# A hybrid decoder layer on eight cores: the sample group's state update by VectorE, weights cast in DRAM during block 0, uneven turns, and the delta-rule norm by token tiles

**Profile.** The page is one execution under the profiler, slowest core; times in us unless marked ns, Lnnn a source line. Parts: engine busy times, 40 slices in busy tenths (PEclk is TensorE's granted clock), DMA queues, the critical chain, the costliest instruction groups (busy, mean ns, idle before and its releaser), DMA issues.

```text
span 3238.5 us, 58131 instructions; the slowest of 8 cores (3190.3 to 3238.5 us)
## 1 busy us (share of the span) xinstructions
PE 2227.2 (69%) x19321; PEld 1794.4 (55%) x19321; DVE 1736.7 (54%) x3534; ACT 1385.8 (43%) x3047; POOL 219.0 (7%) x319
## 2 busy tenths in 40 slices
PE   1566688766655877676777678767876686668682
PEld 1444566555544656565565557555755575557572
DVE  1233455555524655666666566665666566666420
ACT  0233344335513455445534553465346544644220
POOL 2111001101111000000000000000000001000000
PEclk9877566688877989798988898888988898889796
DMA  8998434469897643576366526762666266626369
GB/s 120 189 209 170 126 103 137 105 210 210 149 207 180 195 146 118 192 230 207 95 201 223 195 92 212 221 203 79 207 213 217 78 212 205 225 76 220 129 164 73
DMA packets 292334, 546.03 MB, mean 169 GB/s; under 512 B 47744, under 2 KB 176208, under 8 KB 292032
## 3 DMA queue, kind: packets, MB, share of 16 engines
q1 hardware_dynamic: 163376, 399.35, 39.4%
q0 software_dynamic: 128672, 142.97, 23.4%
HBM read 516.09 MB, written 77.93 MB: 183 GB/s over the span
## 4 chain that ended last, share of the span: by engine, by line
PE 42%; DVE 20%; DMA 13%; issue 11%; ACT 10%; SPq 2%; DVEq 1%; ACTq 0%; POOL 0%; POOLq 0%
PE PS L386 20%; PE PS L395 5%; DMA wslot<-w_in 4%; PE PS L1971 3%; DVE tmpA_p L1246 2%; DMA scr<-wslot 2%; DMA wslot<-scr 2%; DMA wslot<-w_up 2%; PE PS L758 2%; PE PS L752 2%; DVE hnT_p L370 1%; ACT xn_p L346 1%; PE PS L735 1%; DMA wslot<-w_down 1%; PE PS L1507 1%
## 5 line engine op out<-in xcount | busy, mean ns | idle before, releaser
L386 PE MATMUL PS<-hnT_p,wslot 128*128 128x256 bf16 x7424 | 961.9, 290 | 146.4 <-DMA wslot<-w_in 51.5
L386 PEld LDWEIGHTS PS<-hnT_p,wslot 128*128 128x128 bf16 x7424 | 749.9, 104 | 296.7 <-issue 168.5
L1246 DVE SCALAR_TENSOR_TENSOR tmpA_p<-CIN_p,cw,tmpA_p 128x256 f32<-128x256 f32 x576 | 279.0, 484 | 61.7 <-DVE tmpA_p L1246 1.4
L1971 PE MATMUL PS<-wslot,FA_p 128*128 128x256 bf16 x1408 | 170.5, 280 | 65.5 <-DMA wslot<-scr 36.7
L1971 PEld LDWEIGHTS PS<-wslot,FA_p 128*128 128x128 bf16 x1408 | 139.2, 100 | 88.1 <-issue 69.4
L2080 DVE TENSOR_TENSOR FA_p<-tmpA_p,PS 128x256 bf16<-128x256 f32 x176 | 73.4, 420 | 210.1 <-PE PS L386 149.3
L1507 PE MATMUL PS<-WA_p,WB_p 128*128 128x128 bf16 (+1 forms) x512 | 106.3, 265 | 80.7 <-ACT WA_p L1612 35.6
L378 PE MATMUL PS<-ident_b,xn_p 128*128 128x128 bf16 x400 | 39.8, 276 | 153.5 <-DVE xn_p L361 153.2
L1243 DVE TENSOR_SCALAR tmpA_p<-CIN_p,cw 128x256 f32<-128x256 f32 x192 | 68.1, 355 | 140.9 <-ACT CIN_p L1195 138.4
L2056 DVE TENSOR_TENSOR XF_p<-XF_p,PS 128x256 f32<-128x256 f32 x128 | 53.7, 419 | 164.0 <-PE PS L1971 139.3
L395 PE MATMUL PS<-wslot,FA_p 128*128 128x256 bf16 x1024 | 129.6, 279 | 12.7 <-DVE FA_p L1857 11.1
(11 more groups left out here) (427 smaller groups left out, 4730.1 us busy)
## 6 DMA issues: line engine op xcount, KB each, us to landing
wslot<-scr SPq DMA_DIRECT2D x606, 512.0 KB, 4.7
scr<-wslot SPq DMA_DIRECT2D x90, 512.0 KB, 8.0
wslot<-w_in POOLq DMA_DIRECT2D x36, 512.0 KB, 24.0
XF_p<-cmk POOLq DMA_DIRECT2D x16, 1024.0 KB, 7.1
wslot<-scr SPq DMA_DIRECT2D x28, 384.0 KB, 5.1
ORX_p<-xp POOLq DMA_DIRECT2D x8, 1024.0 KB, 6.8
FA_p<-sret POOLq DMA_DIRECT2D x16, 512.0 KB, 5.4
XF_p<-sgdn POOLq DMA_DIRECT2D x16, 512.0 KB, 5.1
```

Of the source, the lines that this page charges most:

```text
L386: ins = E.e.matmul(pb(b, ntok), lhsT=wv(t, k, ncols, j * 128, 128), rhs=src[:, k * ntok:(k + 1) * ntok], start=(k == 0), stop=(k == nk - 1))
L1246: E.e.scalar_tensor_tensor(out=CACC[r][:], in0=CIN[cc % 8][:, i:i + TB], scalar=cw[:, i * 24 + cc:i * 24 + cc + 1], in1=CACC[r][:], op0=AL ...
L1971: ins = E.e.matmul(pb(b, WC)[0:P.tw, :], lhsT=P.FA[:, kk * P.tb + tau * P.tw: kk * P.tb + (tau + 1) * P.tw], rhs=wv(tiles[g][1], k, WC, 0, ...
```

**Timings so far.**

- median of 3 runs: 3254.11 us
- profiled execution: its own time: 3239.99 us
- its span on the slowest core (core 1): 3238.5 us
- spans of the eight cores: 3190.3 to 3238.5 us
- granted TensorE clock of the cores, mean: 0.825 to 0.844 of full speed
- TensorE matmul / VectorE / ScalarE busy: 2227.2 / 1736.7 / 1385.8 us
- 350 to 400 us (inside block 0's mixers): TensorE busy, granted clock, DMA share: 38.92 us, 0.57, 0.41
- 900 to 1000 us (inside block 1's mixers): TensorE busy, granted clock, DMA share: 58.01 us, 0.79, 1.16

**Computes.**

```python
def layer(x, s_ret, s_gdn, conv_buf, mk, mv, ...):
    # retention:    S = gamma * S + k^T v ;  o = q S
    # gated delta:  S = e^g (I - beta k k^T) S + beta k v^T ;  o = q^T S
    y, s_ret, s_gdn, conv_buf = mixer_block(rmsnorm(x, norm_mix_g), s_ret, s_gdn, conv_buf, ...)
    x = x + y
    x = x + cross_attn(rmsnorm(x, norm_x_g), mk, mv, w_xq, w_xo)
    x = x + swiglu(rmsnorm(x, norm_ffn_g), w_gate, w_up, w_down)

# in mixer_block:
    proj = (h @ w_in).astype(f32)                      # 1024 -> 9232
    o_r, s_ret_new = retention_chunked(rq, rk, rv, s_ret)
    o_g, s_gdn_new = gated_delta_chunked(gq, gk, gv, beta, g, s_gdn)
    o_g = rmsnorm(o_g, gdn_norm_g) * jax.nn.silu(z)    # the "delta-rule norm", over the 128 values of a head
    merged = jax.nn.sigmoid(ga) * y_a + jax.nn.sigmoid(gb) * (o_g @ w_branch_b)
    return merged @ w_out, s_ret_new, s_gdn_new, conv_new
```

**Modification.** Four things are changed at once.

1. Sample states. Before, TensorE makes both outer products from f32 operands (row masks made by ScalarE, products of 16 rows into PSUM), and VectorE adds them to the decayed state. After, TensorE only spreads a row over all partitions: v is held as three bf16 parts stacked on partitions 0, 32 and 64, and a matmul with a 0/1 column broadcast to 128 columns gives v on every partition; for the delta rule the same PSUM region also gets minus k times the state, from an f32 column broadcast. ScalarE multiplies the state by its decay in place, and VectorE does `psum * k + state`. The buffers for states become three; SyncE issues the loads as well as the stores.
2. Weights. The 8 branch tiles and the first 24 post tiles (`PRE`) are cast from DRAM to DRAM by GpSimd's queue during block 0's mixers, two after each sample. Their first use becomes a load from scratch.
3. Turns. From block 1 on, the fill makes one step a turn instead of two during the first tile's recurrence and the last tile's chain.
4. The delta-rule norm (`rn`) is taken per 128-token tile instead of per half of the heads, and the first tile's runs beside the last tile's recurrence.

At the start, GpSimd makes its constants ahead of its first six casts, and SyncE issues the memory rows ahead of the constants.

```diff
-def merge_with(fill, *gens):
+def merge_with(fill, n, *gens):
 ...
-        next(fill, None)
+        for _ in range(n - 1):
+            next(fill, None)
 ...
+        branch_at = 12 + NW_PROJ + 1
+        PRE = plan[branch_at:branch_at + NW_BRANCH] + [k for k in plan[branch_at + NW_BRANCH + NW_PROJ:] if first_use[k] > branch_at + NW_BRANCH][:2 * NS - NW_BRANCH]
+
+        def pool_precast(E, key):
+            n, (W, r0, nk, c0, ncols) = PRE.index(key), key
+            src = WD[W][r0:r0 + nk * 128, c0:c0 + ncols].rearrange("(k p) c -> p k c", p=128)
+            E.e.dma_start(out=scratch[key].rearrange("p (k c) -> p k c", c=ncols), in_=src).then_inc(*K.to(f"w_pre{n // 4}", n, 16))
 ...
+        def dve_split(E, name, n, x, hi, mid, lo):   # x -> three bf16 parts, five operations
 ...
         def pe_smix(E):
 ...
-                    for h in range(GH):
-                        ins = E.e.matmul(PS[:, bu * 512 + h * 128: bu * 512 + (h + 1) * 128], lhsT=QKk[:, h * 128:(h + 1) * 128], rhs=Rr[:, h * 128:(h + 1) * 128],
-                                         start=True, stop=True)
-                    ins.then_inc(*K.to("s_u", b))
 ...
+                    for n in range(2):
+                        ins = E.e.matmul(pb(ba + n), lhsT=one_of(b), rhs=V3[:, n * 512:(n + 1) * 512], start=True, stop=True)
+                    ins.then_inc(*K.to("s_a", b))
 ...
+                    for h in range(GH):
+                        o = PS[:, bk * 512 + h * 128: bk * 512 + (h + 1) * 128]
+                        E.e.matmul(o, lhsT=kTs[:, h * NS + b:h * NS + b + 1].to_broadcast([128, 128]), rhs=SGin[b % 3][:, h * 128:(h + 1) * 128], start=True, stop=False)
+                        ins = E.e.matmul(o, lhsT=one_of(b), rhs=BV3[:, h * 128:(h + 1) * 128], start=False, stop=True)
+                    ins.then_inc(*K.to("s_k", b))
 ...
         def dve_smix(E):
 ...
+                        E.e.scalar_tensor_tensor(out=S[:, sl], in0=PS[:, ba * 512 + h * 256: ba * 512 + (h + 1) * 256], scalar=kTr[:, h * NS + b:h * NS + b + 1], in1=S[:, sl],
+                                                 op0=ALU.mult, op1=ALU.add).then_inc(*K.to("s_sr", (b, h)))
 ...
+                        E.e.scalar_tensor_tensor(out=S[:, sl], in0=PS[:, bk * 512 + h * 128: bk * 512 + (h + 1) * 128], scalar=kTg[:, h * NS + b:h * NS + b + 1], in1=S[:, sl],
+                                                 op0=ALU.mult, op1=ALU.add).then_inc(*K.to("s_sg", (b, h)))
 ...
+        def act_smix(E):
 ...
+                    for h in range(RH):
+                        sl = slice(h * 256, (h + 1) * 256)
+                        E.e.activation(out=S[:, sl], in_=S[:, sl], func=AF.Copy, scale=float(_GAM[h])).then_inc(*K.to("s_srp", (b, h)))
 ...
+                    for h in range(GH):
+                        sl = slice(h * 128, (h + 1) * 128)
+                        E.e.activation(out=S[:, sl], in_=S[:, sl], func=AF.Copy, scale=EGB[:, b * 8 + h:b * 8 + h + 1]).then_inc(*K.to("s_sgp", (b, h)))
 ...
         def mixers(E, blk, ret, setup, chain, rec, gn, rn, post, snorm):
 ...
-            r = ret(E, blk)
-            merge_with(post, setup(E, blk, 0), *([snorm(E)] if blk == S_NORM else []))
+            r, few = ret(E, blk), 1 if blk else 2
+            merge_with(post, 2, setup(E, blk, 0), *([snorm(E)] if blk == S_NORM else []))
             for tau in range(NT):
-                merge_with(post, chain(E, blk, tau, 0), chain(E, blk, tau, 1), r, *([gn(E, blk)] if tau == NT - 1 else []))
-                merge_with(post, *([setup(E, blk, tau + 1)] if tau + 1 < NT else []), rec(E, blk, tau, 0), rec(E, blk, tau, 1))
-            merge_with(post, r, rn(E, blk))
+                last = tau == NT - 1
+                merge_with(post, few if last else 2, chain(E, blk, tau, 0), chain(E, blk, tau, 1), r, *([gn(E, blk)] if last else []))
+                merge_with(post, 2 if last else few, *([] if last else [setup(E, blk, tau + 1)]), rec(E, blk, tau, 0), rec(E, blk, tau, 1), *([rn(E, blk, 0)] if last else []))
+            merge_with(post, 2, r, rn(E, blk, 1))
             merge(post)
 ...
         def pool_all(E):
             cast = lambda n: [pool_wload(E) for _ in range(n)]
+            pool_consts(E)
             cast(6)
-            pool_consts(E)
 ...
+            for b in range(NS):
+                E.wait_ge("s_sg", (b, GH - 1))
+                for key in PRE[2 * b:2 * b + 2]:
+                    pool_precast(E, key)
+            cast(NW_BRANCH)
```

More of the change, by code:

```diff
@@ L222, in weight_plan @@
         post += [("w_down", r0, nk, h * WC, WC) for r0, nk in DOWN_PARTS]
-    plan = full("w_xk") + full("w_xv") + full("w_xk") + proj + [("ph", n, 0, 0, 0) for n in range(3)] + branch
+    plan = full("w_xk") + full("w_xv") + full("w_xk") + proj + [("ph", n, 0, 0, 0) for n in range(1)] + branch
     for _ in range(NBLK - 1):
@@ L286, in write_program @@
             last_use[key] = i
-        kept = lambda i: plan[i][0] != "ph" and first_use[plan[i]] == i and last_use[plan[i]] > i
+        kept = lambda i: plan[i][0] != "ph" and is_cast(i) and last_use[plan[i]] > i
         scratch = {}
@@ L291, in write_program @@
                 scratch[key] = nc.dram_tensor(f"scr{len(scratch)}", [128, key[2] * key[4]], BF16, kind="Internal").ap()
-        arrives = lambda i: (f"w_cast{i % NSLOT}" if first_use[plan[i]] == i else f"w_load{i % NSLOT}", i)
+        is_cast = lambda i: first_use[plan[i]] == i and plan[i] not in PRE
+        arrives = lambda i: (f"w_cast{i % NSLOT}" if is_cast(i) else f"w_load{i % NSLOT}", i)
         def next_tile(E):
@@ L300, in next_tile, with stored @@
             return i
+        branch_at = 12 + NW_PROJ + 1
[4 more added lines that the diff above has]
+            E.e.dma_start(out=scratch[key].rearrange("p (k c) -> p k c", c=ncols), in_=src).then_inc(*K.to(f"w_pre{n // 4}", n, 16))
+        def stored(E, key):
+            if key in PRE:
+                g = PRE.index(key) // 4
+                E.wait_ge(f"w_pre{g}", g * 4 + 3)
+            else:
+                E.wait_ge(f"w_kept{first_use[key] % NSLOT}", first_use[key])
         def slot_free(E, i):
             if i >= NSLOT and plan[i - NSLOT][0] == "ph":
-                E.wait_ge("s_u", NS - 1)
+                E.wait_ge("s_gdn_out2", NS - 2); E.wait_ge("s_sgb", NS - 2)
             elif i >= NSLOT:
@@ L325, in sp_weight @@
                 E.e.dma_start(out=scratch[key], in_=wslot[s][:, 0:key[2] * key[4]]).then_inc(*K.to(f"w_kept{s}", i, 16))
-            elif first_use[key] < i:
+            elif not is_cast(i):
                 slot_free(E, i)
-                E.wait_ge(f"w_kept{first_use[key] % NSLOT}", first_use[key])
+                stored(E, key)
                 E.e.dma_start(out=wslot[s][:, 0:key[2] * key[4]], in_=scratch[key]).then_inc(*K.to(*arrives(i), 16))
@@ L502, in write_program @@
         X = [T.xt(SB)(0) for T in (QI, QX, QF)]
[L504 to L509, removed]
+        I3 = sbt("I3", [96, NS])
+        PH = plan.index(("ph", 0, 0, 0, 0))
+        RV = fv(hnT2)[0:NS, :]
+        SGin = [XF[:, 0:1024], XF[:, 1024:2048], fv(wslot[PH % NSLOT])]
+        SRin = [fv(FA)[:, 0:1024], fv(FA)[:, 1024:2048], fv(hnT2)]
+        V3, EGB, kTg = FA[0:96, 4096:5120], fv(FA)[:, 2560:2688], fv(FA)[:, 2688:2816]
+        BV3, kTs, kTr = P.xn[0][0:96, :], fv(P.xn[1])[:, 0:128], fv(P.xn[1])[:, 128:192]
         SGob, SRob = hnT[:, 0:1024], hnT[:, 1024:2048]
+        KR, BVf = fv(TTf)[0:NS, :], [fv(t)[0:NS, :] for t in QTdT]
+        BVm, BVl = [KtG[0:NS, n * 512:(n + 1) * 512] for n in range(2)], [VtG[0:NS, n * 512:(n + 1) * 512] for n in range(2)]
+        one_of = lambda b: I3[:, b:b + 1].to_broadcast([96, 128])
         PJq = [fv(t)[0:NS, :] for t in (QTdT[0], QTdT[1], KtG, VtG, rtl, vnw)]
@@ new lines, in dve_sprep @@
+            E.e.memset(BV3, 0.0).then_inc(*K.to("s_dt", "z"))
+            E.wait_ge("s_dt", "z")
+            for n in range(2):
+                dve_split(E, "bv", n, BVf[n], BV3[0:NS, n * 512:(n + 1) * 512], BVm[n], BVl[n])
+            E.wait_ge("s_egb", 0); E.wait_ge("s_l2", "k")
+            E.e.tensor_tensor(out=hb(kTs), in0=hb(kTg), in1=pb(K.bank("egb"), 128, 128).rearrange("p (b h) -> p h b", h=8), op=ALU.mult).then_inc(*K.to("s_l2", "ks"))
+            E.wait_ge("s_bv3", 3); E.wait_ge("s_fm", "kTr")
@@ new lines, in dve_split @@
+        def dve_split(E, name, n, x, hi, mid, lo):
+            E.wait_ge("s_dt", (4, n)) if name == "bv" else E.wait_ge("pj", pj_key("rv", 768))
+            E.e.tensor_copy(out=hi, in_=x).then_inc(*K.to("s_split", (name, n, 0)))
+            E.wait_ge("s_split", (name, n, 0))
+            E.e.tensor_tensor(out=x, in0=x, in1=hi, op=ALU.subtract).then_inc(*K.to("s_split", (name, n, 1)))
+            E.wait_ge("s_split", (name, n, 1))
+            E.e.tensor_copy(out=mid, in_=x).then_inc(*K.to("s_split", (name, n, 2)))
+            E.wait_ge("s_split", (name, n, 2))
+            E.e.tensor_tensor(out=x, in0=x, in1=mid, op=ALU.subtract).then_inc(*K.to("s_split", (name, n, 3)))
```

(151 more changed lines are left out.)

108 lines of the change are left out of this document (35 added, 73 removed).

**Predicted.** It saw room in block 0's serial chain per sample and block 1's waits for casts. Wins of 60, 55, 28 (norm) and 10 us (turns), less 8 for splitting rows, gave -145 us: 3254 to 3110 us, range 3040 to 3195.

**After the run.** Change in run time: +1.4%.

The changed kernel takes 3262.13 us (median of 5 runs, 3258.71 to 3366.31) against 3214.25 us for the kernel before in the same comparison: ratio 1.0137, 95% interval 1.0109 to 1.0164, that is 44 us slower. The ratio leaves out the runs in which one die was held at a lower clock, which the two medians include. The changed kernel's profiled execution took 3258.71 us, with a span of 3257.2 us on core 7; the median span of the eight cores went from 3212.4 to 3247.4 us.

The account below looks back on a forecast made before the run.

Parts of the forecast that it names:

- the uneven turns bring little, 10 us: Fill turns from block 1 on: one step instead of two in two stretches was to win 10 us.
- I count 60 us won: Block 0's mixers: outer products, sum and mask, 143 us, leave; row spreads, scalings and casts come; 60 us won.
- close to full: DMA in block 0's mixers: share 0.41, plus 32 casts of some 5 to 6 us each.
- 90 us is the most, 55 won: Block 1: period about 414 us against 324 in later blocks; 24 of 46 casts gone, 55 us won.
- The 414 us: Block 1's period before the change as the prediction took it, against 324 us in later blocks.
- 3.5 us x 8: Delta-rule norm's tail, 10 us in each block: half moves under the recurrence, 28 us won over eight blocks.
- 8 us lost: Ahead of block 0's mixers: splitting the rows was to cost 8 us.
- The strongest way to miss: Scalings and DRAM casts slow the state stream; block 0 lengthens, block 1 gets scratch late; about 3250 us, not faster.

**Why the prediction was wrong.**

It forecast 3110 us (3040 to 3195) from 3254, that is 145 us won; the kernel became 1.37% slower, 44 us. With the turns made even again and no casts in DRAM, the kernel took 0.9896 of the time before, 33 us less: the rest of the change wins. The main cause of the loss is the uneven turns. Making them even again, with nothing else changed, took 57 us off the changed kernel; leaving the casts out as well took off another 21 us. In the other order the casts come to 38 us and the turns to 39, and each of these figures is good to some 11 to 16 us only. The medians of the cores, up to the start of block 7's mixers, don't depend on the order: the uneven turns cost 41 to 42 us and the casts in DRAM 25 to 26.

- **The step that failed first: "the uneven turns bring little, 10 us" won.** They lost some 40 to 57. With one step of the fill a turn in two stretches, the post part of the block before ends beside the delta-rule norm and no longer some 20 us ahead of it. Three things follow, by the medians of block 3. The final norm of that block slips in between the delta-rule norm's operations: from its logarithm to the first branch product it takes 10.8 us instead of 5.3 with even turns. The last branch tiles, issued just as long after the first branch product, land in 10.3 us instead of 5.0, and TensorE waits for them: the branch part takes 34.5 us instead of 29.2. The mixers up to the norm are 0 to 4 us longer in blocks 3 to 6. With a fraction of the samples' cache to load, these tiles landed in 8.1 us and the branch part fell to 32.0 us, while the norm's tail stayed at 10.8; so those loads are a small part of the loss (58 us instead of 65 over blocks 2 to 6), and most of it comes with the late end of the fill itself. What else slows the tiles, and what the 28 more table loads on ScalarE cost, was not tried. The forecast read the row of the norm's tail without asking what would stand beside it once the fill ended later.
- **Block 0: "I count 60 us won", with the casts beside the samples at next to no cost.** Its mixers went from 299.9 to 322.9 us. Without the casts in DRAM they take 262.4 us, 37.5 less than before. The casts were seen to bring DMA "close to full" and then priced as if they cost the samples little. They were taken at 5 to 6 us each, which no run shows: they took 8.5 to 25.4 us to land, 17 in the median. With them a state takes 17.9 us to land instead of 6.3 (medians), the share of DMA is 1.04 instead of 0.51, TensorE waits 56 us for states, and the mixers are 60 to 65 us longer than without. 17 to 19 of these come back in the branch part, whose tiles are ready, so that block 0's period is 43 to 46 us longer. The Trainium skill, DMA: Bandwidth & Descriptors, section Queues, rings and completion order, says that each DMA engine takes packets in turn from the queues that have work. The state loads on SyncE's queue, almost three times slower beside the casts on GpSimd's, are in line with that; the turns themselves show in no run here.
- **The other part of the same sum: the order of the program.** The forecast took 143 us of rows off the chain, put about 45 us of row spreads and 60 us of scalings on, partly beside the rest, and counted 60 won. The terms were near: without the casts the row spreads kept TensorE busy for 51 us, the scalings ScalarE for 60.5; the state's product, which was not in the sum, grew from 57.3 to 65.6. What was missing is that the order of the program kept a round of 11 to 13 us a sample: TensorE did this sample's output, which waits for ScalarE and VectorE, ahead of the next sample's products. With the next sample's products taken first, and no casts, the mixers took 241.3 us, 58.6 less than before, which is what the forecast had counted, but in an order that the change didn't have. What holds them there was not settled.
- **Block 1: "90 us is the most, 55 won".** The size came out, in part by luck. The 414 us fit the distance from the end of block 0's mixers to the end of block 1's, which, taken at the norm's logarithm, is 413 us on the one core read and 407.5 in the medians; after the change it is 349.7, so 58 were won. But with even turns it is 371.2: the casts and the rest of the change won 36, and 22 more came with the uneven turns, which were not counted here. This is the one block in which they help, probably because the late fill waits for casts there anyway. Part of the win was paid for in block 0, where the casts now run: up to the end of block 1's mixers the kernel gained 29 us and not 58.
- **The norm: "3.5 us x 8".** Its tail did shrink, by 2.7 us with even turns, from 8.0 to 5.3. But the mixers up to it grew, from 197.2 to 199.4 us in blocks 3 to 6 to 198.7 to 200.9 us, and the periods are 325.4 to 327.9 against 327.3 to 329.9 us: less than 3 us a block.
- **Splitting the rows: "8 us lost".** The mixers start 5.8 us later after (327.0 against 321.2), and 5 to 10 us later in the kernels of the experiments. The order of the first loads was changed as well, and the two were not tried apart.
- **The strongest way to miss was named:** scalings and casts slow the states so far that block 0 takes longer and gives back what block 1 wins, 3250 us. The part about block 0 came true, by the casts and not by the scalings; but block 1 kept its win, and the larger loss was in the part that the forecast had put aside. That the measured 3262 us lies close to the 3250 is luck.

**What to carry to other kernels.**

Moving fill work later is not free because it keeps the same instructions: ask what else starts at the new end (a norm's operations in the engines' order, the next stage's first weights) and read the rows there. Room in the DMA's share is room only for traffic that nobody waits for: here casts on another queue took a state's load from 6.3 to 17.9 us, and the loop with three buffers paid for it in every turn. And rows taken off a chain come out of the time only as far as the program's order lets the next round start: look for the instruction that waits for this round and stands ahead of the next one's first.

**What the runs showed of the hardware.**

The time to load f32 weights into TensorE grew with their columns: 128 rows by 16 columns took 144 ns (before, L758), and 128 by 128 columns 256 to 291 ns, against 129 ns for 96 by 128 in bf16. The latter two were taken with even turns and no casts in DRAM, at a granted clock of 0.69, and the first at 0.61. ScalarE's in-place scaling of 128 columns took 388 ns and of 256 columns 409 ns, where 1024 columns to bf16 take 1041 ns. Neighbouring passes overlap in the trace: the 192 scalings of the 16 samples add up to 76 us by these means and kept ScalarE busy for 60.5 us, 3.8 us a sample. A load of ScalarE's function tables took 1.28 us each time. The mean granted clock inside block 0's mixers was 0.61 of full speed before and 0.63 after (335 to 590 us), so nearer to the lower of its two levels, 1.2 and 2.4 GHz, though TensorE's busy time there fell from 209 to 128 us. From 335 to 540 us it was 0.68 with even turns and no casts, and 0.73 with the products reordered as well.
